# The 128-row item runs merged with a 64-row item, group by group, in a mixture-of-experts kernel

### What is the reference?

```python
T, D_MODEL, N_EXPERTS, TOP_K, MOE_D_FF = 256, 1024, 8, 2, 3584

def swiglu(x, w1, w3, w2):
    return (jax.nn.silu(x @ w1) * (x @ w3)) @ w2

def moe_swiglu(x, router_w, w1, w3, w2):
    logits = (x @ router_w).astype(F32)
    top_val, top_idx = lax.top_k(logits, TOP_K)
    top_w = jax.nn.softmax(top_val, axis=-1)
    gates = jnp.sum(jax.nn.one_hot(top_idx, N_EXPERTS, dtype=F32) * top_w[..., None], axis=-2)
    y = jnp.zeros(x.shape, F32)
    for e in range(N_EXPERTS):
        y = y + gates[..., e:e + 1] * swiglu(x, w1[e], w3[e], w2[e]).astype(F32)
    return y.astype(x.dtype)

# layer 1 of 2:
h = h + token_mixers(rms_norm(h, attn_norm_w[1]), ...)
h = h + moe_swiglu(rms_norm(h, ffn_norm_w[1]), router_w[0], moe_w1[0], moe_w3[0], moe_w2[0])
gate = jax.nn.sigmoid(rms_norm(h, ple_norm_w[1]) @ ple_gate[1])
h = h + (p[1] @ ple_proj[1]) * gate
return rms_norm(h, final_norm_w)
```

### Which lines change?

The rounds become "first", s0 (64), both (ms of 64 rows and mb of 128 rows), s2 (64), w1 and w2 (96), a loop of 64 and the last 64. In the round "both" each group j is done for ms and then for mb, and their loads stand in the ring in that order; ms and mb each have their own selection, scatter matrix, result and product buffers. Items of 64 rows had two product buffers in turn and still have them outside this round. The number of items, their rows, the loads and the ring of 14 slots stay as they were. Cut to its core (the last part is TensorE's):

```diff
-LAST_ITEM = WHOLE0 - 1
-PAIRS, RUN, TURN, LAST = 1, 2, 3, 4
-ROUND_PHASE = {"to_whole": PAIRS, "to_small": PAIRS, "small": RUN, "turn": TURN, "third": TURN, "last": LAST}
-BEFORE = {"to_whole": "to_small", "to_small": "to_whole", "small": "small", "turn": "small", "third": "turn", "last": "third"}
-AFTER = {"to_whole": "to_small", "to_small": "to_whole", "small": "small", "turn": "third", "third": "last"}
-WRAPS = {"to_whole": 1, "to_small": 0, "small": 1, "turn": 0, "third": 0, "last": 0}
-ROWS = {"to_small": WIDE, "third": P}
+STATIC, RUN, LAST = 1, 2, 3
+ORDER = ("first", "s0", "both", "s2", "w1", "w2", "small", "last")
+MEMBERS = {name: (name,) for name in ORDER} | {"both": ("ms", "mb")}
+AFTER = {"first": "s0", "s0": "both", "both": "s2", "s2": "w1", "w1": "w2", "w2": "small", "small": "small"}
+BEFORE = {"s0": "first", "both": "s0", "s2": "both", "w1": "s2", "w2": "w1", "small": "small", "last": "small"}
+ROUND_OF = {member: name for name in ORDER for member in MEMBERS[name]}
+ROWS = {"w1": WIDE, "w2": WIDE, "mb": P}
+ITEM_OF = {"s0": 0, "ms": 1, "s2": 2, "w1": WHOLE0, "w2": WHOLE0 + 1, "mb": NI - 1}
+LOOPED = 3
...
+def round_tiles(t, name):
+    members = MEMBERS[name]
     for j in range(1, NJ):
-        t.add(("A", ph, j), 0, "a")
-        if j == WEIGHED:
-            t.add(("GT", ph), 7, "a")
-        t.add(("TT", ph, j - 1), 6, "v")
-        if j == NJ - 1 and ph != "last":
-            gather_tiles(t, ph)
-        t.add(("B", ph, j), 1, "v")
-    if ph != "last":
-        t.add(("A", ph, 0), 0, "a")
-    t.add(("TT", ph, NJ - 1), 6, "v")
-    for m in range(2 if whole_now(ph) else 1):
-        t.add(("YY", ph, m), 4 + m, "av" if ph == "last" else "a")
-    if ph != "last":
-        t.add(("B", ph, 0), 1, "v")
-        for m in range(2):
-            scatter_tiles(t, ph, m)
+        for ph in members:
+            t.add(("A", ph, j), 0, "a")
+            if j == WEIGHED:
+                t.add(("GT", ph), 7, "a")
+            t.add(("TT", ph, j - 1), 6, "v")
+            if j == NJ - 1 and ph == members[-1]:
+                gather_tiles(t, name)
+            t.add(("B", ph, j), 1, "v")
+    for i, _ in next_members(name)[:1]:
+        t.add(("A", begun(name, i), 0), 0, "a")
+    for ph in members:
+        t.add(("TT", ph, NJ - 1), 6, "v")
+        for m in range(2 if whole_now(ph) else 1):
+            t.add(("YY", ph, m), result_bank(ph, m), "av" if ph == "last" else "a")
+    for i, _ in next_members(name):
+        if i:
+            t.add(("A", begun(name, i), 0), 0, "a")
+        t.add(("B", begun(name, i), 0), 1, "v")
+    if name != "last":
+        for ph in members:
+            for m in range(2):
+                scatter_tiles(t, ph, m)
...
+    def rest_of_round(name):
         for j in range(1, NJ):
-            group(ph, j)
-            down(ph, j - 1)
-        if ph != "last":
-            group(ph, 0, "A")
-        down(ph, NJ - 1)
-        if ph != "last":
-            group(ph, 0, "B")
-
-    group("first", 0)
-    turns, rounds, signals, per_signal = list(order), {}, {}, {}
-    for ph, phase in ROUND_PHASE.items():
-        start = signals.setdefault(phase, early[0])
+            for ph in MEMBERS[name]:
+                group(ph, j)
+                down(ph, j - 1)
+        following = next_members(name)
+        for i, _ in following[:1]:
+            group(begun(name, i), 0, "A")
+        for ph in MEMBERS[name]:
+            down(ph, NJ - 1)
+        for i, _ in following:
+            group(begun(name, i), 0, "B" if i == 0 else "AB")
...
+        pick, pickg = ([part(at, 256).rearrange("p (b s) -> p b s", b=NB) for at in ats]
+                       for ats in ((4096, beside + D), (4352, beside + D + 256)))
+        back = [part(at, 256) for at in (4608, beside + D + 512)]
...
+        ysb = [part(at, D) for at in (4864, beside)]
...
+                load(expert_slot(None, static[n]), static, n)
+            expert = {"s0": None}
+            for n in range(n_before + ITEM_RING, n_run + ITEM_RING):
+                key = static[n] if n < n_run else plan["rounds"]["small"][n - n_run]
+                member = member_of(key[1])
+                if len(expert) == 1 and member not in expert:
+                    sp.wait_ge(s_tab, 1)
+                if member not in expert:
+                    expert[member] = expert_of(LOOPED if member == "small" else ITEM_OF[member])
+                load(expert_slot(expert[member], key), through_run, n)
+            rounds = sp.value_load(table[0:1, NI:NI + 1], min_val=1, max_val=1 + MORE)
+                here, following = expert_of(r + LOOPED), expert_of(r + (LOOPED + 1))
+                for k in range(ITEM_RING, per_load + ITEM_RING):
+                    key = plan["rounds"]["small"][k % per_load]
+                    load(expert_slot(following if k >= per_load or "+" in key[1] else here, key), through_run, n_run + k, Now(RUN, r))
+            last_expert = expert_of(rounds + LOOPED)
+            for n in range(n_run + ITEM_RING, n_end):
+                load(expert_slot(last_expert, through_last[n]), through_last, n, Now(LAST, rounds))
+            for g in range(len(plan["gates"])):
+                load(stream[n_stream - DEPTH + g], through_last, n_gates + g, Now(LAST, rounds))
...
+            def rest_of_round(name, now=None):
+                members, following = MEMBERS[name], next_members(name)
                 for j in range(1, NJ):
+                    for ph in members:
+                        up("A", ph, j, now)
+                        if j == WEIGHED:
+                            scatter_matrix(ph, now)
+                        drained(pe, ("B", own(ph, j - 1), j - 1), "v", now, 1 if name == "small" and j == 1 else 0)
+                        gathers = j == NJ - 1 and ph == members[-1] and name != "last"
+                        if gathers:
+                            gather_ready(name, now)
+                        turn(ph, j - 1, now)
+                        if gathers:
+                            gather(name, now)
+                        up("B", ph, j, now)
+                        down(ph, j - 1, now)
+                for i, member in following[:1]:
+                    drained(pe, ("GA", begun(name, i), 1 if whole_now(member) else 0), "a", now)
+                    up("A", begun(name, i), 0, now)
+                for ph in members:
+                    drained(pe, ("B", ph, NJ - 1), "v", now)
+                    turn(ph, NJ - 1, now)
+                    down(ph, NJ - 1, now)
+                for i, member in following:
+                    if i:
+                        drained(pe, ("GA", begun(name, i), 1 if whole_now(member) else 0), "a", now)
+                        up("A", begun(name, i), 0, now)
+                    up("B", begun(name, i), 0, now)
+                if name != "last":
+                    for ph in members:
+                        for m in range(2):
+                            scattered(ph, m, now)
 
```

More of the change, by code:

```diff
@@ L39 @@
 NBIG = NE - NS
-PAIRED = NBIG - 1
 def most_extra_items():
@@ L291, in ple_tiles, with rows_of_item, begun, member_of @@
             turn_tiles(t, 3, [(c, c) for c in EARLY])
+def rows_of_item(ph):
+    return ROWS.get(ph, HALF)
+def begun(name, i):
+    return f"{name}+{i}"
+def member_of(ph):
+    if "+" not in ph:
+        return ph
+    name, i = ph.split("+")
+    return MEMBERS[AFTER[name]][int(i)]
 def rows_now(ph):
-    return ROWS.get(ph, HALF)
-def rows_next(ph):
-    return ROWS.get(AFTER.get(ph), HALF)
+    return rows_of_item(member_of(ph))
 def whole_now(ph):
     return rows_now(ph) > HALF
-def whole_next(ph):
-    return rows_next(ph) > HALF
+def own(ph, j):
+    if j:
+        return ph
+    name = ROUND_OF[ph]
+    return begun(BEFORE[name], MEMBERS[name].index(ph))
+def buffer_of(ph, j):
+    member = member_of(ph)
+    name = ROUND_OF[member]
+    return MEMBERS[name].index(member) if len(MEMBERS[name]) > 1 else j % 2
+def place_of(ph):
+    member = member_of(ph)
+    return MEMBERS[ROUND_OF[member]].index(member)
+def next_members(name):
+    return list(enumerate(MEMBERS[AFTER[name]])) if name in AFTER else []
 def first_gather_tiles(t):
@@ L312, in first_gather_tiles, with gathered_whole_first, gather_tiles, result_bank @@
         t.add(("GA", "first", half), 2 + half, "a")
-def gather_tiles(t, ph):
-    for half in range(2 if whole_next(ph) else 1):
-        t.add(("GA", ph, half), (7, 5)[half], "a")
+def gathered_whole_first(name):
+    return sorted(next_members(name), key=lambda n: -rows_of_item(n[1]))
+def gather_tiles(t, name):
+    for i, member in gathered_whole_first(name):
+        for half in range(2 if whole_now(member) else 1):
+            alone = len(MEMBERS[AFTER[name]]) == 1
+            t.add(("GA", begun(name, i), half), (7, 3)[half] if alone or whole_now(member) else 2, "a")
 def scatter_tiles(t, ph, m):
     for b in range(NB):
-        t.add(("SC", ph, b, m), ((2, 6), (7, 3))[m][b] if ph == "last" else 2 + b, "v")
```

(190 more changed lines are left out.)

214 lines of the change are left out of this document (86 added, 128 removed).

### What does the profiler show before the change?

The page is one execution under the profiler, slowest core; times in us unless marked ns, Lnnn a source line. Parts: engine busy times, 40 slices in busy tenths (PEclk is TensorE's granted clock), DMA queues, the critical chain, the costliest instruction groups (busy, mean ns, idle before and its releaser), DMA issues.

```text
span 1467.6 us, 29592 instructions
## 1 busy us (share of the span) xinstructions
PE 1421.0 (97%) x12824; PEld 1057.8 (72%) x12824; DVE 514.9 (35%) x876; ACT 387.8 (26%) x632; POOL 132.8 (9%) x176
## 2 busy tenths in 40 slices
PE   9999999999999999999999999999998899999987
PEld 8999899999899986559995469995543433334545
DVE  5977765556688873101001010001010010001024
ACT  7666543334765833010000010001010000000015
POOL 2662000000047400000000000000000000000000
PEclk9999999999999999999999999999999999999998
DMA  8562355445644429999999999999999999988990
GB/s 348 196 184 92 122 197 198 173 172 201 217 161 164 136 111 421 421 421 419 419 419 420 420 422 419 418 420 421 421 420 420 421 420 398 333 287 305 416 383 29
DMA packets 81233, 454.41 MB, mean 310 GB/s; under 512 B 16336, under 2 KB 25936, under 8 KB 27088
## 3 DMA queue, kind: packets, MB, share of 16 engines
q1 hardware_dynamic: 80816, 450.94, 77.5%
q0 software_dynamic: 288, 1.59, 0.3%
HBM read 447.89 MB, written 4.60 MB: 308 GB/s over the span
## 4 chain that ended last, share of the span: by engine, by line
PE 81%; DMA 9%; SPq 5%; DVE 3%; ACT 1%; issue 1%; POOL 0%; DVEq 0%; ACTq 0%
PE ps L2739 16%; PE ps L2746 10%; PE ps L2755 10%; PE ps L2276 8%; PE ps L2278 7%; PE ps L2277 7%; PE ps L2753 6%; DMA upper<-in_experts 6%; SPq L926 5%; DMA raw<-in_experts 2%; PE ps L2283 2%; PE ps L2284 2%; PE ps L2287 2%; PE ps L2823 2%; PE ps L2725 1%; DMA raw<-in_stream 1%
## 5 line engine op out<-in xcount | busy, mean ns | idle before, releaser
L1441 ACT ACTIVATE work<-ps 128x256 f32<-128x256 f32 (+2 forms) x56 | 24.5, 438 | 730.8 <-PE ps L2739 389.3
L868 DVE TENSOR_TENSOR wlo<-raw,whi 128x2048 fp32r<-128x2048 f32 x85 | 197.9, 2352 | 26.2 <-ACT whi L864 26.2
L1957 DVE COPY attn<-ps 128x256 f32<-128x256 f32 (+2 forms) x56 | 27.5, 491 | 456.1 <-PE ps L2778 456.1
L2276 PE MATMUL ps<-xh,whi 128*128 128x256 f32 x656 | 187.2, 285 | 0.0
L2739 PE MATMUL ps<-raw,attn 128*64 128x256 f32 (+1 forms) x1200 | 173.4, 426 | 12.4 <-DMA raw<-in_experts 9.0
L2278 PE MATMUL ps<-xh,wlo 128*128 128x256 f32 x656 | 184.2, 281 | 0.0
L2277 PE MATMUL ps<-xl,whi 128*128 128x256 f32 x656 | 184.1, 281 | 0.0
L2739 PE MATMUL ps<-upper,attn 128*64 128x256 f32 (+1 forms) x1200 | 171.6, 424 | 12.4 <-DMA upper<-in_experts 12.4
L864 ACT CAST whi<-raw 128x2048 fp32r<-128x2048 f32 x85 | 160.5, 1910 | 1.5 <-DMA raw<-in_stream 1.4
L2739 PEld LDWEIGHTS ps<-upper,attn 128*64 128x64 f32 x1200 | 84.3, 137 | 88.5 <-issue 29.4
L2739 PEld LDWEIGHTS ps<-raw,attn 128*64 128x64 f32 x1200 | 83.8, 137 | 86.0 <-issue 45.0
(11 more groups left out here) (393 smaller groups left out, 2035.4 us busy)
## 6 DMA issues: line engine op xcount, KB each, us to landing
raw<-in_experts SPq DMA_DIRECT2D x144, 1024.0 KB, 24.2
upper<-in_experts SPq DMA_DIRECT2D x144, 1024.0 KB, 24.4
raw<-in_stream SPq DMA_DIRECT2D x85, 1024.0 KB, 5.2
work<-in_experts SPq DMA_DIRECT2D x48, 1024.0 KB, 24.7
m_rows<-work SPq DMA_DIRECT2D x2, 768.0 KB, 4.8
work<-x_inv_rows SPq DMA_DIRECT2D x2, 768.0 KB, 5.2
work<-xt_rows SPq DMA_DIRECT2D x2, 768.0 KB, 6.8
cst<-in_consts SPq DMA_DIRECT2D x1, 1131.5 KB, 13.4
```

The costliest lines, as they stand in the source:

```text
L868: nc.vector.tensor_tensor(lower_slot(n), landed_slot(n), upper_slot(n).bitcast(F32), ALU.subtract).then_inc(s_lo, 1)
L2276: pe.matmul(out, ah, bh, start=start, stop=False)
```

### How long did it take before?

| what | value |
|---|---|
| median of 3 runs | 1468.27 us |
| profiled execution, its own time | 1469.4 us |
| its span | 1467.6 us, granted clock 0.995 |
| PE busy over the span | 1421.0 us (97%) |
| expert loads | 144 raw + 144 upper + 48 work, 1024 KB each |
| first expert load issued | 541.75 us |
| first expert matmul (A of the first item) | 568.32 us |
| end of the last expert matmul | about 1422 us |

### What was predicted before the run?

The prediction took the DMA stream and TensorE as two nearly saturated limits, coupled by the 14-slot ring. TensorE would end near 1400 instead of about 1420 us, the tail perhaps costing 1 to 3: net about 18 less, 1450 us, range 1442 to 1460.

### What happened to the run time?

New time over old: 0.9935, so faster.

Over 20 runs of each, taken side by side, the kernel after takes 1459.45 us (1457.37 to 1471.51) and the kernel before 1469.05 us: a ratio of 0.9935 (95% interval 0.9924 to 0.9947), or 9.6 us less. The profiled execution after has a span of 1455.5 us against 1467.6 us, and a granted clock of 0.996 against 0.995. It is the quickest of its 20 runs (1457.37 us), while the profiled one before lies at its median (1469.4 us), so differences read from the two traces come out some 2 us larger than those of the medians. So it is faster, by about half of what was forecast.

The account below looks back on a forecast made before the run.

Parts of the forecast that it names:

- What bounds the kernel: Whole kernel: DMA stream (336 loads, 836 us) and TensorE are both nearly saturated; the 14-slot ring (35 us) limits lending between them.
- Merging costs TensorE nothing: Merged round: the pair takes just its two items' TensorE times, 157 + 84 us, with nothing added for switching.
- The counter-scenario: Merged round: each of 14 switches leaves TensorE 3 us idle, adding over 40 us, for about 1480 us.
- the merged pair was taken to fit into the ring: Merged round: pair ends at 889 us with the stream 12 to 13 loads ahead; no lost stream charged.
- the sum: Item-by-item walk: first item ends at 649 us, later ones to 1216; stream ends at 1395, TensorE near 1400.
- The other throttle: Second 96-row item: lead would be 18 loads, ring holds about 12, so 12 to 15 us of stream are lost.
- where an unhindered stream would end: End of the load stream if never held back: near 544 + 836 = 1381 us.
- What was thought of the kernel before: Kernel before: 128-row and last 64-row items keep TensorE full and throttle the stream, losing some 7 + 25 us of DMA.

### Why was the prediction right in direction and half right in size?

**The main cause.** The gain of 9.6 us is stream time not lost. Expert loads of 1 MB flow through a ring of 14 slots, most of them 2.49 us apart, and the stream stops whenever 14 loads lie unused. Before, the 128-row item and the last 64-row item kept TensorE continuously busy and the stream stood still for 31.9 us in sum (the prediction had read 7 + 25 us from the windows); after, for 23.3 us, 8.6 us less. In the traces the last expert load landed 9.3 us earlier (1408.9 against 1418.2 us; 0.8 us of it is an earlier first load), and the last expert item ended 11.3 us earlier (1410.93 against 1422.26 us), since before TensorE was also 2 us behind the stream. That the depth of the ring sets the time was shown by cutting it alone from 14 to 12 slots: the kernel after went from 1459.45 to 1464.18 us.

**What bounds the kernel: right.** The prediction named stream and TensorE as two nearly saturated limits, with group costs of 10.86, 16.33 and 21.33 us for 64, 96 and 128 rows against 15 us of stream. After, the end follows the stream: TensorE waits for nearly each of the last loads, 13.7 us in all behind 1240 us, where before it waited for none after 1170 us. The steady rate is 421 GB/s. The Trainium skill, DMA: Bandwidth & Descriptors, "Where 436 GB/s comes from", puts the ceiling of the SBUF ports at 435 GB/s, and the trace comes within 4% of it; the same section says that the HBM side, about 358 GB/s, binds such transfers, but here, with one core running, the measured rate lies well above that, and the measurement decides.

**Merging costs TensorE nothing: right.** The counter-scenario was 3 us of idle time at each of 14 switches, over 40 us, and a time of about 1480 us (1450 + 42 us would be 1492 us; the prediction doesn't say what takes up the rest). A merged group takes 32.47 us against 10.86 + 21.33 = 32.19 us for the two apart.

**The step that failed: the merged pair was taken to fit into the ring.** The prediction started the pair at 649 us, with TensorE level with the stream, ended it at 889 us and 12 to 13 loads behind, and charged nothing for that, though it put what the ring holds at about 12 loads further on in the same sum. In the trace TensorE was already some 9 us behind there, since it must still finish the first item's last product and its scatter after that item's last load has landed. The pair's scatter ended at 906.4 us, and some 7 us before it belong to the first groups of the next item, so that the pair was done some 10 us later than the 889 us of the sum. That is about 4 loads more, 16 to 17 in all by that reckoning, and the ring of 14 overflowed: 8.6 us of stream lost, where the sum had none. The other throttle, at the second 96-row item, was put at 12 to 15 us and measured 14.7 us.

**A term mis-sized: where an unhindered stream would end.** The prediction took 1381 us, 336 loads at 2.49 us each. With the 128-row item cut to 96 rows in the old order, the ring never held the stream back, and still the last load landed at 1392.84 us, 12 us later: the loads landed 2.53 us apart on average ((1392.84 - 545.86)/335), most of them 2.48 us, and nine of them 3.9 to 4.1 us. In the kernel after part of this lag falls together with the throttling: the last load landed at 1408.9 us instead of 1395 us, 14 us late, of which 8.6 us come from the merged round and, by difference, some 5 us from this term. TensorE ended 2 us behind that load instead of the 5 us of the sum, near 1411 us and not near 1400 us. The prediction also had TensorE at 1420 us before (1422 measured).

**What was thought of the kernel before: partly wrong.** It was read as having a surplus of loads at its end. With two slots less the old order lost 3.4 us (1472.36 us), so it had about 2 us to spare.

**Order or merging?** The order alone made it worse: with the pair taken apart at the same place the kernel takes 1473.96 us, 4.9 us more than before the change, and merging then takes 14.5 us off. With the wide items apart from each other and still unmerged it takes 1467.09 us, no different from before within the interval. Interleaving a narrow and a wide item group by group makes TensorE fall behind at (32.2 - 29.9)/12 = 0.19 us a load instead of 1.06 us a load in the 128-row item alone, and it is this peak that the ring must hold. Where no single item overruns the ring, the arrangement of all of them decides: with the 128-row item cut to 96 rows (its last 32 rows left out) the unmerged alternation of 96- and 64-row items takes 1442.34 us, and the merged order, which still has two 96-row items in a row, 1448.05 us. What merging would give at the old place, late in the kernel, or with the two 96-row items spread as well, was not measured.

### What carries over to other kernels?

When loads run through a ring ahead of an engine, and the total times of both are close, walk the ring's lead from item to item: each item adds (engine time - load time), the lead is cut at zero (the engine waits) and at the ring's size (the stream waits), and a stop of the stream costs time once the engine waits for loads again. With the same work and the same loads, the order and the grain in which cheap and dear items alternate moved this kernel by 14.5 us. Two slots less (5.0 us of loads) cost 4.7 us where the stream set the end and 3.4 us where TensorE did by 2 us; more slots were not tried. Start such a walk from where the engine really stands, closing work included: a few microseconds of initial lag decide whether the peak still fits. And take the pace of the loads from the landings over a long stretch, not from the step between two: here 2.53 us against 2.49 us, 12 us over 335 loads.

### What was not expected of the hardware?

With one core running, 1 MB loads held 419 to 422 GB/s for hundreds of microseconds beside a TensorE that was 96 to 99% busy (645 to 1065 us of the kernel before), and nothing in the rates showed that one disturbed the other. The landings show what the rates hide: with the stream never held back, nine of 335 steps between landings took 3.9 to 4.1 us instead of 2.48 us, and bytes ran ahead of complete loads. What surprised is how linear the time is: over kernels from 1448 to 1474 us, the time less the lost stream stayed within 2.1 us.
